# Two modulation groups moved into attention, a new order of rows and weights, row turns between products, and output stages with other tails

**Profiler page.** One profiled execution on the slowest core, in us unless ns is written; L12 is line 12 of the kernel. 1 busy time (PEld: TensorE's weight loads), 2 busy tenths in 40 slices (PEclk: granted clock), 3 DMA queues, 4 the chain that ended last, 5 costly groups with the idle time before them and its releaser, 6 DMA issues.

```text
span 4212.8 us, 44627 instructions
## 1 busy us (share of the span) xinstructions
PE 3916.2 (93%) x16066; PEld 2134.7 (51%) x16066; DVE 1758.3 (42%) x3692; ACT 1380.3 (33%) x3360; POOL 707.3 (17%) x902
## 2 busy tenths in 40 slices
PE   5999899999999999988999997999999999958995
PEld 2444466655444566555465665445556544423332
DVE  2443566345353565354266545012223202343445
ACT  3433555123233554233344444112223312111113
POOL 1012000032012000131043334002212101002331
PEclk8999999999999999999999998999999999979998
DMA  5010210122111231122001002001100110159886
GB/s 239 0 40 21 80 51 21 33 81 71 58 41 41 107 119 37 37 65 102 21 6 37 20 21 90 14 26 52 42 32 21 62 40 30 63 218 386 317 311 229
DMA packets 88167, 346.24 MB, mean 82 GB/s; under 512 B 20984, under 2 KB 52864, under 8 KB 69136
## 3 DMA queue, kind: packets, MB, share of 16 engines
q1 hardware_dynamic: 69520, 304.55, 19.5%
q0 software_dynamic: 18432, 38.85, 2.6%
HBM read 400.91 MB, written 37.83 MB: 104 GB/s over the span
## 4 chain that ended last, share of the span: by engine, by line
PE 75%; DVE 5%; ACT 3%; issue 2%; DMA 2%; POOL 1%; POOLq 0%; DVEq 0%; SPq 0%; ACTq 0%
PE psum L88 33%; PE psum L94 8%; PE psum L1562 6%; PE psum L1983 5%; PE psum L3168 5%; PE psum L881 4%; PE psum L904 4%; PE psum L3190 3%; PE psum L2210 2%; DMA arena<-hn_scratch,arena 1%; PE psum L1399 1%; PE psum L2167 1%; PE psum L312 1%; PE psum L1914 1%; DVE arena L175 0%
## 5 line engine op out<-in xcount | busy, mean ns | idle before, releaser
L88 PE MATMUL psum<-arena 128*128 128x512 f32 (+4 forms) x4704 | 1813.5, 544 | 32.3 <-DVE arena L2715 13.6
L88 PEld LDWEIGHTS psum<-arena 128*128 128x128 f32 (+1 forms) x4704 | 877.3, 188 | 903.2 <-issue 821.3
L94 PE MATMUL psum<-arena 128*128 128x128 f32 (+2 forms) x3024 | 444.4, 281 | 63.3 <-DMA arena<-hn_scratch,arena 8.1
L94 PEld LDWEIGHTS psum<-arena 128*128 128x128 f32 (+2 forms) x3024 | 344.1, 143 | 264.7 <-issue 163.7
L1983 PE MATMUL psum<-arena 128*128 128x512 f32 (+1 forms) x640 | 291.7, 583 | 9.0 <-DVE arena L2011 4.8
L1562 PE MATMUL psum<-arena 128*128 128x512 f32 x576 | 263.9, 607 | 8.4 <-DVE arena L1748 8.4
L3168 PE MATMUL psum<-arena 128*64 x512 | 232.1, 607 | 22.8 <-issue 11.0
L3169 PE MATMUL psum<-arena 128*64 128x512 f32 x512 | 232.2, 607 | 0.0
L175 DVE SCALAR_TENSOR_TENSOR arena<-psum,arena 128x512 f32<-128x512 f32 (+1 forms) x100 | 60.5, 605 | 404.4 <-ACT arena L172 404.4
L170 ACT ACTIVATE arena<-psum 128x512 f32<-128x512 f32 (+1 forms) x100 | 52.9, 529 | 489.8 <-PE psum L88 489.8
L904 PE MATMUL psum<-arena 64*128 64x512 f32 (+1 forms) x800 | 166.2, 547 | 19.1 <-ACT arena L994 11.3
(11 more groups left out here) (395 smaller groups left out, 4797.8 us busy)
## 6 DMA issues: line engine op xcount, KB each, us to landing
arena<-w_gu SPq DMA_DIRECT2D x32, 2048.0 KB
arena<-w_ada SPq DMA_DIRECT2D x24, 2048.0 KB
arena<-w_dn SPq DMA_DIRECT2D x32, 1024.0 KB
arena<-w_in SPq DMA_DIRECT2D x12, 2048.0 KB
arena<-w_out SPq DMA_DIRECT2D x6, 2048.0 KB
arena<-gate_rows_scratch SPq DMA_DIRECT2D x36, 256.0 KB, 3.4
x_scratch<-arena SPq DMA_DIRECT2D x18, 512.0 KB, 3.1
arena<-x SPq DMA_DIRECT2D x16, 512.0 KB, 10.0
```

Of the source, the lines that this page charges most:

```text
L88: ins = e.matmul(out, l, r, start=(i == 0), stop=(i == n - 1))
L94: ins = e.transpose(o, i, idn)
```

**Starting point.**

- median of three runs: 4207.16 us
- profiled execution: 4214.54 us, span 4212.8 us
- TensorE busy (PE): 3916.2 us, 93% of the span
- VectorE, ScalarE, GpSimd busy: 42%, 33%, 17%
- mean granted TensorE clock: 0.969
- chain that ended last: PE 75%, DVE 5%, ACT 3%, issue 2%, DMA 2%

**Task.**

```python
# each of the two layers; the second keeps no context output
mod_lat = silu(c) @ w_ada[l] + b_ada[l]          # shift, scale, gate: 3 x 1024
xn = rms_norm(x, g_norm) * (1 + sc) + sh         # the same for ctx with mod_ctx
(au, av, az, bq, bk, bv, bz, cq, ck, cv, co, cz, cg) = split(xn @ w_in)
y_a = gmlp(au, av, az); y_b = attend(bq, bk, bv, bz); y_c = mlstm(cq, ck, cv, co, cz, cg)
x = x + gt * (concat(y_a, y_b, y_c) @ w_out)
...
x = rms_norm(x, g_final)
# the third block: context rows ctx_2 and latent rows x
h = modulate(rms_norm(x, norm_mix), shift, scale)
q, k, v, gate, low_rank = h @ w_in_2 ...         # GLA decays from low_rank @ gla_lr_w + gla_lr_b
```

**Modification.** Layer 0 computes four modulation groups at the start and the last two in attention, ahead of the six of layer 1; attention of layer 0 has a group every four units in place of every six. Rows and weights are loaded in another order. Three tiles are normalized ahead of the gMLP products, the other seven between them, and the meeting after the norm is gone. GpSimd scales keys ahead of writing the ones. The copy of the first tile's last two blocks (`yc`) goes from VectorE to ScalarE, and a head norm of VectorE stands ahead of the second scores. In layer 1 the two context tiles are normalized, turned and multiplied with the low-rank columns in the last rounds of the output stage; two product tiles of the first GLA head stand around the last turn. The low-rank weight has a place of its own (`wlr8`) in place of a slot, and the first GLA weight takes the slot; small constants are loaded earlier.

```diff
+        def ada_later(l):
+            return [(0, 4), (0, 5)] + [(1, g) for g in range(6)] if l == 0 else [(2, g) for g in range(12)]
-        wseq = [("ada", 0, g) for g in range(6)]
+        wseq = [("ada", 0, g) for g in range(4)]
...
         def sp_rows_in(e):
             for t in range(NT):
+                if t == 3:
+                    load_w(e, ("ada", 0, 3), I["w_ada"][0][3], 512, proj.of("ada", 0, 0))
+                    load_w(e, ("in", 0, 1), I["w_in"][1][0], 512, proj.of("ada", 0, 1))
+                if t == 5:
+                    load_w(e, ("in", 0, 0), I["w_in"][0][0], 512, proj.of("ada", 0, 2))
                 e.dma_start(Y[:, t, :], rows(0, t)).then_inc(*rows_in[t].by("in", 0))
-            for g in range(3, 6):
-                load_w(e, ("ada", 0, g), I["w_ada"][0][g], 512, proj.of("ada", 0, g - 3))
 
         def pe_ada0(e):
...
+            for g in range(4):
+                pe_ada(e, 0, g, pad0, P[0])
+                pe_ada_turn(e, 0, g, mrow0, P[1], vcop)
+                if g == 2:
+                    for t in range(3):
+                        pe_norm(e, t)
...
+        def norm_banks(t):
+            return [(P[6], P[7]), (P[4], P[5]), (P[2], P[3])][t] if t < 3 else (P[6], P[7])
...
+        def pe_norm(e, t):
+            e.wait_ge(*(vmul if t < 3 else gmul).of("norm", 0, t))
+            if t >= 3:
+                u = 0 if t == 3 else t - 1
+                e.wait_ge(*acop.of("norm", 0, u))
+                e.wait_ge(*vcop.of("norm", 0, u))
+            pe_norm_turn(e, 0, t, *norm_banks(t))
...
         # pe_gm_tile
             mm(e, P[t % 2][:, c0:512], [(xnT[:, k, tile(t)], w1[:, k, c0:512]) for k in range(8)]
                ).then_inc(*proj.by("gm1", l, t))
+            if l == 0 and 3 <= t + 2 < NT:
+                pe_norm(e, t + 2)
...
         # a_gm, between the copies of a tile
+                            if l == 0 and 3 <= t + 2 < NT:
+                                a_norm_out(e, 0, t + 2, norm_banks(t + 2)[0])
+                                if t + 4 < NT:
+                                    a_norm_stats(e, t + 4)
...
         def ada_steps(l, u):
-            ng, step = (6, 6) if l == 0 else (12, 2)
+            ng, step = (8, 4) if l == 0 else (12, 2)
...
         # g_ml
             for p, t in enumerate(ML4):
-                g_ones(e, l, t)
                 for q in INC_AT.get(p, ()):
                     g_kw(e, l, q)
+                g_ones(e, l, t)
...
         def normed(l):
-            return [[0, 1] if l else []] + [[t] for t in tiles_of(l)]
+            return [[]] + [[t] for t in tiles_of(l)]
...
         # pe_out
+            def ctx_turn(u):
+                e.wait_ge(*vmul.of("norm", l + 1, u))
+                e.wait_ge(*vmul.of("num", l, N - 1))
+                if u:
+                    e.wait_ge(*acop.of("norm", l + 1, u - 1))
+                    e.wait_ge(*vcop.of("norm", l + 1, u - 1))
+                pe_norm_turn(e, l + 1, u, P[2], P[3])
...
+                if l == DEPTH - 1 and n >= N - 2:
+                    ctx_turn(n - N + 2)
...
             if l == 0:
                 e.wait_ge(*vmul.of("outg", l, ts[-1], 1))
                 pe_gm_tile(e, l + 1, 0)
+            else:
+                for u in range(NC_T):
+                    pe_lr(e, u)
+                pe_gla_first(e, 0)
             norm_turn(N)
+            if l == DEPTH - 1:
+                pe_gla_first(e, 1)
             low_rank(N)
...
         # a_out
             a_head_norm(e, l, 0)
+            e.wait_ge(*turned.of("yc", l))
+            e.activation(yT[:, 6:8, tile(ts[0])], P[5][:, 256:512].rearrange("p (j x) -> p j x", j=2), ACT.Copy
+                         ).then_inc(*acop.by("yc", l))
             a_head_norm(e, l, 1)
...
         # v_out
+            v_head_norm(e, l, 0)
             v_scores(e, l, 1)
-            v_head_norm(e, l, 0)
             v_heads(e, l, 1)
             v_head_norm(e, l, 1)
...
-            e.wait_ge(*turned.of("yc", l))
-            e.tensor_copy(yT[:, 6:8, tile(ts[0])], P[5][:, 256:512].rearrange("p (j x) -> p j x", j=2)).then_inc(*vcop.by("yc", l))
...
+        def pe_gla_first(e, f):
+            if f == 0:
+                e.wait_ge(*vmul.of("num", 1, NL_T - 1))
+                e.wait_ge(*acop.of("norm", 2, NC_T - 1))
+                e.wait_ge(*vcop.of("norm", 2, NC_T - 1))
+            for q in range(4):
+                pe_gla_tile(e, 0, f, q)
```

More of the change, by code:

```diff
@@ L200, in program @@
         top = al.at
-        wseq = [("ada", 0, g) for g in range(6)]
+        def ada_later(l):
+            return [(0, 4), (0, 5)] + [(1, g) for g in range(6)] if l == 0 else [(2, g) for g in range(12)]
+        wseq = [("ada", 0, g) for g in range(4)]
         for l in range(DEPTH):
-            wseq += [("in", l, g) for g in (0, 1, 2, 3, 5)]
-            wseq += [("ada", l + 1, g) for g in range(6 * (l + 1))]
+            wseq += [("in", l, g) for g in ((1, 0, 2, 3, 5) if l == 0 else (0, 1, 2, 3, 5))]
+            wseq += [("ada",) + a for a in ada_later(l)]
             wseq += [("in", l, 4), ("in", l, 6), ("out", l, 0), ("out", l, 1)]
-        wseq += [("lr",)]
         wseq += [("gla", 0), ("gla", 1), ("gg", 0), ("gla", 2), ("gla", 3), ("gg", 2)]
@@ L294, in ada_src, with ada_before @@
             return I["w_ada"][n][g] if n < 2 else I["w_ada2"][g]
+        def ada_before(n, g):
+            if (n, g) == (1, 0):
+                return (0, 5)
+            return (n, g - 1) if g and (n, g) != (0, 4) else None
         def g_pad(e, n, pad):
@@ L317, in v_ada_row @@
             e.wait_ge(*proj.of("ada", n, g))
-            if g:
-                e.wait_ge(*turned.of("ada", n, g - 1))
+            if ada_before(n, g):
+                e.wait_ge(*turned.of("ada", *ada_before(n, g)))
             e.tensor_copy(mrow, bank.rearrange("p (j c) -> p j c", j=4)).then_inc(*vcop.by("ada", n, g))
@@ L343, in program @@
         keep = al.at
+        al.at += 11520
         mrow0, pad0 = al(4, 128), al(2, 128)
@@ L360, in pe_ada0 @@
             e.wait_ge(*vmul.of("ones"))
-            for g in range(6):
-                pe_ada(e, 0, g, pad0, P[(2 * g) % 8])
-                pe_ada_turn(e, 0, g, mrow0, P[(2 * g + 1) % 8], vcop)
-        def v_ada0(e):
-            for g in range(6):
-                v_ada_row(e, 0, g, mrow0, P[(2 * g) % 8])
-                v_ada_mod(e, 0, g, P[(2 * g + 1) % 8])
+            for g in range(4):
[4 more added lines that the diff above has]
+                        pe_norm(e, t)
+        def v_ada0(e):
+            for g in range(4):
+                v_ada_row(e, 0, g, mrow0, P[0])
+                v_ada_mod(e, 0, g, P[1])
+                if g == 2:
+                    for t in range(3):
+                        v_norm_scale(e, t)
         def v_am(e, l):
             M = mod_of(l)
-            e.wait_ge(*vmul.of("ada", l, 5 if l < 2 else 11))
+            e.wait_ge(*vmul.of("ada", l, (3, 5, 11)[l]))
             vo.seq(e, e.tensor_scalar(AM, M[:, 8:16, :], 1.0, None, ALU.add))
@@ L396, in v_norm_out, with a_norm_stats, v_norm_scale @@
             ins.then_inc(*vcop.by("norm", l, t))
[L398 to L414, removed]
+        def norm_banks(t):
+            return [(P[6], P[7]), (P[4], P[5]), (P[2], P[3])][t] if t < 3 else (P[6], P[7])
+        def a_norm_stats(e, t):
+            e.wait_ge(*rows_in[t].of("in", 0))
+            ao.seq(e, e.activation(n_sq, Y[:, t, :], ACT.Square, accum_out=n_ss[:, t:t + 1]))
+            a_inv_root(e, n_ss[:, t:t + 1], 1024).then_inc(*arst.by("norm", 0, t))
+        def v_norm_scale(e, t):
+            e.wait_ge(*arst.of("norm", 0, t))
+            e.tensor_scalar(Y[:, t, :], Y[:, t, :], n_ss[:, t:t + 1], None, ALU.mult).then_inc(*vmul.by("norm", 0, t))
         def g_norm(e):
-            e.wait_ge(*arst.of("norm", 0))
-            for t in range(0, NT, 2):
+            for t in range(3, NT):
+                e.wait_ge(*arst.of("norm", 0, t))
                 e.tensor_scalar(Y[:, t, :], Y[:, t, :], n_ss[:, t:t + 1], None, ALU.mult
@@ L447, in sp_gm @@
         def sp_gm(e, l):
[L448 to L451, removed]
+            if l:
+                all_met(e, ("layer", l - 1))
             e.dma_start(wsT, I["w_s"][l]).then_inc(*stage_in.by("w_s", l))
             e.dma_start(bsT, I["b_s"][l]).then_inc(*stage_in.by("gm", l))
-            load_w(e, ("in", l, 2), I["w_in"][2][l], 512, proj.of("ada", 0, 5) if l == 0 else proj.of("out", 0, NT - 1, 1))
+            load_w(e, ("in", l, 2), I["w_in"][2][l], 512, proj.of("ada", 0, 3) if l == 0 else proj.of("out", 0, NT - 1, 1))
             e.dma_start(rope, I["k_rope1"]).then_inc(*qk_in.by("rope", l))
@@ L465, in pe_gm_tile @@
                 e.wait_ge(*w_ready(("in", l, 1)))
+            if l == 0:
+                e.wait_ge(*acop.of("norm", 0, t))
+                e.wait_ge(*vcop.of("norm", 0, t))
             if t > 1:
@@ L469, in pe_gm_tile @@
                ).then_inc(*proj.by("gm1", l, t))
+            if l == 0 and 3 <= t + 2 < NT:
```

(95 more changed lines are left out.)

49 lines of the change are left out of this document (22 added, 27 removed).

**Estimate beforehand.** The prediction took TensorE, busy 93% of the span, to set the end; -8 (start), -8 (output stages) and -20 (end of layer 1) summed to -36 us, so about 4171 us, between 4150 and 4192.

**Outcome.** New time over old: 0.9895, so faster.

The kernel after takes 4165.48 us (median of four runs, 4161.37 to 4169.51) against 4207.65 us before (four runs): a ratio of 0.9895, 95% interval 0.988 to 0.991. The profiled spans are 4212.8 and 4165.7 us.

| stretch | before, us | after, us | difference |
|---|---|---|---|
| start to the first gMLP product | 73.64 | 45.20 | -28.4 |
| gMLP products of layer 0 | 142.96 | 150.76 | +7.8 |
| on to the end of attention, layer 0 | 522.2 | 527.6 | +5.4 |
| mLSTM and output stage, layer 0 | 335.2 | 331.8 | -3.4 |
| layer 1 to the end of attention | 585.1 | 586.8 | +1.7 |

The account below looks back on a forecast made before the run.

Parts of the forecast that it names:

- -8 (start): From the start through attention of layer 0: products start some 28 us earlier, less turns and moved modulation groups, net about -8 us.
- -8 (output stages): Output stages of both layers: of 8.4 and 6.3 us that TensorE waits for the copy and keys, about 8 are taken back.
- -20 us (end of layer 1): End of layer 1: 11.5 idle us filled, some 13 us from half-clock work at full clock, a few given back: about -20 us.
- second projection weight: Start: with 8.5 MB after the third modulation group, it should land near 44.6 us and products start some 28 us earlier.
- cost of turns between products: gMLP products of layer 0: seven tiles turned between products at 1.97 us each, +13.8 us.
- two modulation groups in attention: Attention of layer 0: each moved group adds its 1.92 us and a turn, with waits about +7 us together.
- 11.5 idle us of the tail: End of layer 1: context turns, their low-rank products and the first two GLA tiles now fill these 11.5 us.
- 13 us of half-clock work: End of layer 1: work done at half clock should run at full clock, worth some 13 us beyond the filled idle time.
- turns between products might wait for norm outputs: gMLP, layer 0: some 5 us on each of seven tiles, while the tail stays at half clock: about 4220 us; slower 0.05.

**Why the prediction was right in sum and wrong in its parts.**

The forecast of 4171 us with a range of 4150 to 4192 held the 4165.48 us. Its sum of -8 (start), -8 (output stages) and -20 us (end of layer 1) was made of errors that offset each other, so it is in part luck that the total came out near.

The main cause of the gain is that the two context tiles of layer 1 left the first round of its output stage. In that round their chain (turn, norm, turn, low-rank product, copy) held TensorE idle and then at half clock, and no term of the sum priced it. With this move and the earlier loads that go with it, all else as before, the kernel took 4191.17 us against 4213.88, a ratio of 0.9948 (about 22 us); the round itself went from 52.8 to 34.2 us. Two smaller causes were also run by themselves: the new start gave 4203.2 us against 4212.37, a ratio of 0.9974 (about 11 us), and the copy of the first tile's last blocks on ScalarE gave 4202.98 against 4212.37, a ratio of 0.998 (about 8 us). These three parts sum to 0.98%, the whole change to 1.05%. The new order of keys and ones was not run by itself.

The start: right in mechanism. The second projection weight was to land at about 44.6 us, by 2.5 us per MB; the products began on it at 45.20 us, 28.4 us earlier than before. The cost of turns between products was mis-sized: a row of 1.97 us for 16 records was read as one tile, but a tile's turn has eight records. The seven turns were put at +13.8 us; the gMLP stage grew by 7.8 us, 0.87 us for each turn and 1.7 us for products at half clock just after the wait for the weight (the first 48 records took 22.51 us; at full clock 32 of them take 13.90). The two modulation groups in attention were put at +7 us, and that stretch grew by 5.4. So up to the end of attention the profile gained 15.2 us where 8 were forecast (the three terms as stated add up to 7).

The copy and the keys: right for the copy, and only argued for the keys. About 8 us were forecast for both. The copy's waits fell from 8.4 to 0.9 us, and the copy moved alone was worth about 8 us (2 to 15). Scaling keys ahead of the ones took 5.8 us of waits for GpSimd away and brought 3.1 us of waits for VectorE's states at the same products, so by the waits it gave less than 3 us.

The end of layer 1: the step that failed. It said that the context turns, their low-rank products and two GLA tiles would fill the 11.5 idle us of the tail and win 13 us of half-clock work there, 20 us in all. The lead-in became 5.2 us shorter, 9 us with the 3.9 us of low-rank work that it took in, and up to 4.7 us of that also lie between two executions of the old lead-in (68.06 and 63.3 us). First, the fill stood behind a new wait: the second context low-rank product waits 4.4 us for a ScalarE copy that stands behind the last row's statistics, and the GLA tile comes only after it. Second, GLA tiles done ahead are missing between the six gate products, which then each wait for ScalarE and ran at half clock for a while (2.07 us in place of 1.09 to 1.12). Without the two GLA tiles the kernel took 4162.28 us, a ratio of 0.9876, no worse than with them; with the first of them put ahead of the low-rank products it took 4163.37 us, and in its trace the wait was gone and the lead-in 4.3 us shorter.

What the tail did win seems to come from another part of the change, the earlier load of the gate products' weights, which the sum passes over. Of the 11.5 idle us, 3.95 were a wait for the DMA of the gate products' weights, and the products around it ran at a clock of 0.65. With the context tiles moved and these weights loaded earlier, but no GLA tile ahead, those products took 15.71 us at 1.00 in place of 29.05. No run loads the weights earlier and changes nothing else, so this is read from the traces and not shown by a run.

What made up for the missing 15 us was not in the sum: the context tiles' old place. In the first round of the output stage their chain made TensorE wait 2.5, 1.7 and 2.5 us, next to the 4.9 us for the copy, and a 52.8 us round ran at a granted clock of 0.81. With the context tiles and the loads moved, the copy still on VectorE, the round took 34.2 us at 0.95; with the copy alone moved, 46.5 us at 0.85; with the whole change 29.2 us at 1.00. The waits stood in the list of the kernel before, two of them as "issue", and the prediction does not price them; beside the idle time the round lost some 7.7 us to the clock.

The Trainium skill, "TensorE: Matmul & The Clock Gate", part 1 (the HAM clock gate), says that TensorE's clock is gated to half unless activity releases it. The traces here agree: after the 9.5 us wait for the weight the granted clock was 0.50 from 45 to 47 us and 1.00 from 49 us on, and the same turn takes 1.04 or 1.94 to 1.97 us. Part 4 of that page of the Trainium skill (PE-mode transpose) says that the full clock does not engage for transposes, which do not count as activity in the way products do. The traces here differ: at the start of the kernel before, TensorE did nothing but turns from 54.45 to 72 us, and the granted clock rose from 0.50 (54 to 57 us) to 1.00 (60 to 63.2 us). So the turns in the context work need not be what cost the round its clock; its waits remain, and no run here separates them from the turns.

That turns between products might wait for norm outputs behind ScalarE's gMLP chain, the way in which the time was to come out slower, did not happen: no such wait is in the trace of the gMLP stage, whose 150.76 us are all TensorE work.

**What to carry to other kernels.**

Look for rounds in which the granted clock is low, and price them as idle time plus the work at half clock: four waits of 1.7 to 4.9 us in one 53 us round cost some 18 us here, net of moved work. A dependent side chain (turn, scale, product, copy) belongs where other products stand between its links, and filler belongs ahead of the first wait, taken from a place that does not need it. Count the records of one unit before a timeline row is turned into a cost per tile.

**What the runs showed of the hardware that was not expected.**

A wait's length alone did not set what it cost. After a wait of 3.5 us for the copy in layer 0 of the kernel before, eight product records took 5.40 us in place of 3.70, and the next work ran at full speed; after one of 2.3 us, in the kernel after with the copy put back on VectorE, they took the same 5.40 us. In layer 1 of the kernel before, after 4.9 us, they took 6.23 us and the speed came back too (a turn of 1.09 us at 1822.38); it fell again with the waits of 2.5 and 1.7 us that followed, and with another of 2.5 us the work up to 1843 took up to twice its time.

Waits need not be long: in the lead-in after the change the gate products, with 0.4 to 0.9 us of idle time before each, went from 1.09 to 2.07 us in mid-sequence.

Turns alone brought the clock up at the start of the kernel before: from 0.50 (54 to 57 us) to 1.00 (60 to 63.2 us), with nothing else on TensorE.

Executions of one kernel differ by several us (4201.84 to 4225.17 us in 19 of the kernel before), and stretches at half clock differ in stages that are the same code (a lead-in of 68.06 us at 0.80 or 63.3 us at 0.84). So parts below 0.1% cannot be told from the medians, and a trace shows them only within what such stretches vary.
